# One-hots of four tokens in one VectorE operation, gates multiplied in by GpSimd

### What does this kernel compute?

```python
def block(tb):
    q = jnp.einsum('pd,de->pe', tb, wq).reshape(-1, PEER_HEADS, 2, half)
    s = jnp.einsum('phik,hink->phin', q, subkeys).astype(jnp.float32)
    s1, i1 = lax.top_k(s[:, :, 0], PEER_TOPK)
    s2, i2 = lax.top_k(s[:, :, 1], PEER_TOPK)
    cand = (s1[..., :, None] + s2[..., None, :]).reshape(...)
    cidx = (i1[..., :, None] * PEER_NKEYS + i2[..., None, :]).reshape(...)
    top_s, pos = lax.top_k(cand, PEER_TOPK)
    idx = jnp.take_along_axis(cidx, pos, axis=-1)
    gate = jax.nn.softmax(top_s, axis=-1)
    ue = jnp.take(table_u, idx, axis=0)
    ve = jnp.take(table_v, idx, axis=0)
    act = jax.nn.gelu(jnp.einsum('pd,phkd->phk', tb, ue).astype(jnp.float32), approximate=False)
    return jnp.einsum('phk,phkd->pd', (gate * act).astype(tb.dtype), ve)
```

### What was edited?

VectorE compares the column numbers with both keys of the four tokens in one operation of 1024 elements per partition. GpSimd then multiplies the half of the second key in place by the gates, and TensorE waits for GpSimd in place of VectorE. Both one-hots now lie in one buffer, `hot`, with the same number of groups.

```diff
-        one, two = sb("sg_one", [P, OH, P]), sb("sg_two", [P, OH, P])
+        hot = sb("sg_hot", [P, OH // 4, 2, 4, P])
...
+            @block.gpsimd
+            def _(pool):
+                for n in range(quads):
+                    pool.wait_ge(hot_ready, n + 1)
+                    two = hot[:, n % (OH // 4), 1]
+                    pool.tensor_tensor(two, two, chosenT[:, 2, 4 * n:4 * n + 4].unsqueeze(2).to_broadcast([P, 4, P]),
+                                       ALU.mult).then_inc(two_ready, 1)
+
             @block.vector
...
                 for n in range(quads):
                     if n >= OH // 4:
                         dve.wait_ge(g_done, n - OH // 4 + 1)
-                    t0 = 4 * n % OH
-                    dve.tensor_tensor(one[:, t0:t0 + 4, :], iota.unsqueeze(1).to_broadcast([P, 4, P]),
-                                      chosenT[:, 0, 4 * n:4 * n + 4].unsqueeze(2).to_broadcast([P, 4, P]), ALU.is_equal)
-                    for a in range(4):
-                        t = 4 * n + a
-                        ins = dve.tensor_scalar(two[:, t0 + a, :], iota, chosenT[:, 1, t:t + 1], chosenT[:, 2, t:t + 1],
-                                                ALU.is_equal, ALU.mult)
-                    ins.then_inc(hot_ready, 1)
+                    dve.tensor_tensor(hot[:, n % (OH // 4)], iota.unsqueeze(1).unsqueeze(1).to_broadcast([P, 2, 4, P]),
+                                      chosenT[:, 0:2, 4 * n:4 * n + 4].unsqueeze(3).to_broadcast([P, 2, 4, P]),
+                                      ALU.is_equal).then_inc(hot_ready, 1)
...
-                    pe.wait_ge(hot_ready, n + 1)
+                    pe.wait_ge(two_ready, n + 1)
...
-                        t = (4 * n + a) % OH
-                        mm = pe.matmul(ps[:, 3 + n % 5, P * a:P * a + P], one[:, t, :], two[:, t, :], start=True, stop=True)
+                        h = hot[:, n % (OH // 4)]
+                        mm = pe.matmul(ps[:, 3 + n % 5, P * a:P * a + P], h[:, 0, a, :], h[:, 1, a, :], start=True, stop=True)
```

More of the change, by code:

```diff
@@ L2407, in spread_gates @@
         with core.stage(f"w_in*{W}", "high_ready", "low_ready", "tile_done", "tile_read", "h_ready", "h_stored*3",
-                        "hot_ready", "g_done", "g_read", "g_stored*2") as (
+                        "hot_ready", "two_ready", "g_done", "g_read", "g_stored*2") as (
                 block, w_in, high_ready, low_ready, tile_done, tile_read, h_ready, h_stored,
-                hot_ready, g_done, g_read, g_stored):
+                hot_ready, two_ready, g_done, g_read, g_stored):
             @block.sync
```

### What did one profiled run look like?

The page is one execution under the profiler, slowest core; times in us unless marked ns, Lnnn a source line. Parts: engine busy times, 40 slices in busy tenths (PEclk is TensorE's granted clock), DMA queues, the critical chain, the costliest instruction groups (busy, mean ns, idle before and its releaser), DMA issues. The chain is left out here.

```text
span 3661.1 us, 48827 instructions
## 1 busy us (share of the span) xinstructions
PE 3379.9 (92%) x18596; PEld 2922.0 (80%) x18596; DVE 2515.0 (69%) x4314; ACT 1616.3 (44%) x2670; POOL 680.2 (19%) x433
## 2 busy tenths in 40 slices
PE   7988998998999979999997999899797999999997
PEld 3868987864889978788875886799797888999996
DVE  2646875253787865777774434599995887888887
ACT  3423332323555543665564422433464444444443
POOL 0211110000333321222221000355100111222220
PEclk9989999998999989999998999999899999999999
DMA  5101110341111111111112323444267998999994
GB/s 216 35 24 53 35 30 24 116 187 54 47 47 48 51 36 47 47 53 58 47 47 80 115 88 150 159 138 134 100 223 261 364 358 336 337 344 343 347 348 153
DMA packets 151319, 519.67 MB, mean 142 GB/s; under 512 B 19008, under 2 KB 64944, under 8 KB 131248
## 3 DMA queue, kind: packets, MB, share of 16 engines
q1 hardware_dynamic: 132656, 382.33, 29.5%
q0 software_dynamic: 18432, 134.23, 9.9%
HBM read 473.22 MB, written 43.28 MB: 141 GB/s over the span
## 5 line engine op out<-in xcount | busy, mean ns | idle before, releaser
L350 PE MATMUL ps<-hT_high,ring_twin 128*128 128x384 f32 (+1 forms) x1768 | 691.5, 391 | 66.6 <-DVE ring_twin L3169 35.6
L352 PE MATMUL ps<-hT_high,ring_twin 128*128 128x384 f32 (+1 forms) x1768 | 646.2, 365 | 0.0
L351 PE MATMUL ps<-hT_low,ring_twin 128*128 128x384 f32 (+1 forms) x1696 | 618.0, 364 | 0.0
L350 PEld LDWEIGHTS ps<-hT_high,ring_twin 128*128 128x128 f32 x1768 | 341.2, 193 | 121.0 <-DVE ring_twin L3169 41.1
L352 PEld LDWEIGHTS ps<-hT_high,ring_twin 128*128 128x128 f32 x1768 | 340.1, 192 | 32.0
L351 PEld LDWEIGHTS ps<-hT_low,ring_twin 128*128 128x128 f32 x1696 | 328.0, 193 | 28.9 <-issue 2.9
L2586 POOL DMA_INDIRECT ex_uv<-in_peer_uv,rows_at x128 | 174.0, 1360 | 836.7 <-DVE ex_acc L2690 569.0
L350 PE MATMUL ps<-ex_vh,ex_al 128*128 128x512 f32 x768 | 301.0, 392 | 18.8 <-DVE ex_al L2731 18.8
L351 PE MATMUL ps<-ex_vl,ex_ah 128*128 128x512 f32 x768 | 301.6, 393 | 0.0
L352 PE MATMUL ps<-ex_vh,ex_ah 128*128 128x512 f32 x768 | 301.6, 393 | 0.0
L2252 POOL TENSOR_TENSOR pr_wl<-pr_w,pr_wh 128x1024 fp32r<-128x1024 f32 x54 | 136.7, 2534 | 468.9 <-ACT pr_wh L2311 468.9
(11 more groups left out here) (599 smaller groups left out, 7953.0 us busy)
## 6 DMA issues: line engine op xcount, KB each, us to landing
ex_v<-in_peer_uv SPq DMA_DIRECT2D x128, 512.0 KB, 6.5
ex_u<-in_peer_u SPq DMA_DIRECT2D x68, 512.0 KB, 7.7
pr_w<-in_peer_u SPq DMA_DIRECT2D x60, 512.0 KB, 3.7
ring<-in_w_in_ma SPq DMA_DIRECT2D x48, 512.0 KB, 3.3
gates_by_expert<-sg_gbuf SPq DMA_DIRECT2D x6, 4096.0 KB, 15.0
ex_g<-gates_by_expert SPq DMA_DIRECT2D x32, 768.0 KB, 8.5
ring<-in_w_in_hg SPq DMA_DIRECT2D x40, 512.0 KB, 3.3
ring<-in_w_merge SPq DMA_DIRECT2D x36, 512.0 KB, 3.7
```

Source lines behind the costliest of these rows:

```text
L350: pe.matmul(out, a[1], b[0], start=start, stop=False)
L351: pe.matmul(out, a[0], b[1], start=False, stop=False)
L352: return pe.matmul(out, a[0], b[0], start=False, stop=stop)
```

### How long did it take before?

| what | value |
|---|---|
| median of 3 runs | 3662.38 us (3660.69 to 3663.87) |
| profiled execution, its own time | 3662.98 us |
| its span in the trace | 3661.1 us |
| busy, TensorE matmul | 3379.9 us (92%) |
| busy, VectorE | 2515.0 us (69%) |
| busy, ScalarE | 1616.3 us (44%) |
| busy, GpSimd | 680.2 us (19%) |
| first and last product of a group | 2610.9 us, 2789.1 us |

### What did the forecast say?

VectorE bounds the spreading loop before (178 us), TensorE after (161 us), so at most 17 us can be won. Less a few us for fill, blocking and loads, about 14 us: 3648 us, range 3643 to 3665 us.

### Did it help?

The edit cost 0.88% of the run time.

The changed kernel takes 3696.6 us (median of 4 runs, 3691.24 to 3697.08) against 3662.32 us before (4 runs): a ratio of 1.0088, 95% interval 1.0075 to 1.0101. It is slower by 34 us where 14 us less had been forecast.

A forecast was written before the change was run, and what follows sets the result against it.

The forecast's parts named there:

- the 14 us that had been forecast: Whole kernel: gain of about 14 us, from at most 17 us less a few for fill, blocking and earlier loads.
- a floor of 161 us: Spreading loop: TensorE needs 1.68 us a group over 96 groups, 161 us, and becomes the bound after the change.
- VectorE needs 141 us: Spreading loop after the change: 96 operations of 1.21 us, priced like the 1213 ns subtraction, plus 24 us, below TensorE's 161.
- 125 us in all: Spreading loop: GpSimd's new 512-element multiplies, priced at the nearest row's median of 1300 ns, stay below TensorE's 161 us.
- The ring of four groups: Spreading loop: covers the added latency per group, 1.2 + 1.3 + 0.95 us plus signals, less than four periods.
- The strongest way to the other side: Spreading loop: GpSimd beside busy VectorE runs at 2365 ns, 227 us instead of 178; slower by over 0.2%: chance 0.17.
- its 3711 us: Whole kernel: time forecast if GpSimd's multiply ran at its slowest row, 227 us for the stage instead of 178.

### Why was the prediction wrong?

The main cause of the loss: VectorE's comparison, with both inputs in SBUF, and GpSimd's multiply, which also reads SBUF, run by turns and not side by side, with their reading from SBUF as what they take turns over. The comparison takes 1863 ns in the mean where alone it takes 1225, the multiply 1994 ns where its shortest is 1033, and the unchanged subtraction of a tile's low half went from 1213 to 2016 ns. VectorE's work in the spreading stage came to 173 + 40 = 213 us, and the stage, from the first comparison to the last product, grew from 180 to 214 us. With nothing changed but the comparison's column numbers read from PSUM (and, to make room, one PSUM bank less for the products), the kernel took 3650.25 us in place of 3696.6. That is 13 us less than the kernel before: without the turns the change gives nearly the 14 us that had been forecast.

Point by point:

- *VectorE bounds the loop before, and TensorE is close behind with a floor of 161 us.* Right. With the column numbers in PSUM, and so without the turns, the products ran from 2612.6 to 2776.7 us, 164 us, and TensorE was busy without a gap from 2650 to 2750 us. In the changed kernel, against the forecast, it did not become the bound: it waited for GpSimd 58 times.
- *The merged comparison takes as long as the subtraction of the same size, 1.21 us, and VectorE needs 141 us.* The step that failed. The price holds for VectorE beside an idle GpSimd: 1225 ns in the median when the multiply was left out. It does not hold beside a GpSimd that reads SBUF: 2055 ns. The stage before had no work on GpSimd, so its rows could not tell what the comparison would cost beside it. In place of 96 x 1.21 + 24 = 141 us VectorE's records came to 213 us.
- *GpSimd's multiply takes 1.3 us, 125 us in all.* It failed for the same reason. Undisturbed it was even cheaper than the nearest row (1040 ns in the median with VectorE's column numbers in PSUM), but beside a VectorE that reads two tensors from SBUF it took 2017 ns in the median.
- *The ring of four groups hides the hop over GpSimd.* Right. With a ring of eight the kernel took 3696.99 us, no better, and with GpSimd only writing, so that the hop remained, it took 3650.21 us, with a stage of 166.8 us, the same as with no work on GpSimd at all.
- *The strongest way to the other side: GpSimd at its slowest row, 2365 ns.* The right place, but told as a matter of GpSimd alone, and all ways of being slower had a chance of 0.17. It is mutual: beside each other the comparison went from 1225 to 2055 ns and the multiply from 1040 to 2017 ns in the median. That its 3711 us came within 15 us of the measured time is in part luck: the multiply took 1994 ns in the mean and not 2365, and VectorE, which this reckoning left as it was, set the pace.

The trace of the kernel before already had the disturbance in it. The slowest row of GpSimd's earlier multiply (2365 ns, median 1300) should have been asked for its neighbours. This is that multiply in the timeline of the kernel before, under it VectorE at that time, and then two undisturbed ones:

```profile
1437.15 2.37 POOL L3415 TENSOR_TENSOR ma_ce<-ma_ce,ma_c 128x512 f32<-128x512 f32 x1 [3.73 <-ACT ma_ce L3619]
...
1449.86 1.29 POOL L3415 TENSOR_TENSOR ma_ce<-ma_ce,ma_c 128x512 f32<-128x512 f32 x1 [5.10 <-ACT ma_ce L3619]
1456.97 1.28 POOL L3415 TENSOR_TENSOR ma_ce<-ma_ce,ma_c 128x512 f32<-128x512 f32 x1 [5.82 <-ACT ma_ce L3619]
```

```profile
1436.02 0.69 DVE L3795 TENSOR_TENSOR ma_L<-ma_L,ma_cbm 128x512 f32<-128x512 f32 x1
1436.63 1.75 DVE L3765 TENSOR_TENSOR ma_xw<-ma_xtok,ma_wf 128x1536 f32<-128x1536 f32 x1
1438.80 1.27 DVE L3795 TENSOR_TENSOR ma_L<-ma_L,ma_cbm 128x512 f32<-128x512 f32 x1 [0.42 <-ACT ma_L L3625]
```

The slow multiply began inside a VectorE operation on two SBUF tensors and ended 1.14 us after it. The next such operation of VectorE met the rest of the multiply and took 1.27 us, where the same line beside an idle GpSimd took 0.69. The two multiplies at 1.3 us had an idle VectorE beside them. So the length of the disturbed rows was there, and the way in which both engines lose.

The Trainium skill, page "SBUF — State Buffer", section "Who interferes with whom", states that a VectorE instruction with two SBUF inputs contends with a GpSimd instruction that reads SBUF, not with one that only writes, and that one with at most one SBUF input (outside the two-port modes) does not contend. The runs agree: the comparison took 2055 ns in the median beside the multiply, 1224 ns beside a GpSimd that only writes, and 1224 ns with the other input in PSUM.

### What carries over to other kernels?

Before work goes from VectorE to an idle GpSimd, ask what each reads at the same moment. Here VectorE's operations with two inputs in SBUF and GpSimd's reads came one after the other, and the work was spread once VectorE had one input elsewhere. A small operand that is read again and again, such as a row of column numbers, can be placed in PSUM; here that cost one bank and turned a loss of 34 us into a gain of 13 us. Where a row has a median of 1300 and a longest of 2365 ns, look up the long ones in the timeline before the median goes into a sum.

### What did the runs show of the hardware?

- Two elementwise engines can keep one common period: VectorE alone 1.22 us and GpSimd alone 1.04 us became 1.98 us from start to start for each, in turns; 91 of VectorE's 115 steps from one operation to the next in the stage had that length.
- GpSimd's multiply of 512 elements by an operand broadcast along its innermost axis took 1040 ns by its record when undisturbed (two in a row started 1.13 us apart), less than the 1300 ns of the row that the prediction took for it.
- Reading one input of 1024 elements (128 column numbers, repeated) from PSUM cost VectorE nothing measurable: 1224 ns, against 1225 ns with both in SBUF and GpSimd idle.
- A GpSimd write of 512 elements, 525 ns long, did not slow a VectorE operation with two inputs in SBUF: 1224 ns for the comparison beside it.
